# Hybrid decoder layer on eight cores: history chunks multiplied before their norm, and a new order in the last chunk

**Trace summary.** The page is one execution under the profiler, slowest core; times in us unless marked ns, Lnnn a source line. Parts: engine busy times, 40 slices in busy tenths (PEclk is TensorE's granted clock), DMA queues, the critical chain, the costliest instruction groups (busy, mean ns, idle before and its releaser), DMA issues. The chain is left out here.

```text
span 688.8 us, 13642 instructions; the slowest of 8 cores (676.9 to 688.8 us)
## 1 busy us (share of the span) xinstructions
PE 637.3 (93%) x5573; PEld 592.9 (86%) x5573; DVE 473.1 (69%) x754; ACT 381.5 (55%) x650; POOL 134.4 (20%) x200
## 2 busy tenths in 40 slices
PE   0899999999999999999996889999999999999994
PEld 0788989889898989877994666799999999999994
DVE  4859695969789595963781368487777777774432
ACT  4564937465575737472156477576555555554430
POOL 1451010202010010201010132023333333311121
PEclk9999999999999999999999799999999999999998
DMA  7560303040301304045959624455565655547511
GB/s 200 167 178 28 112 1 138 1 139 1 114 25 28 112 0 141 0 130 177 256 137 125 203 63 137 152 188 178 186 184 180 179 177 175 182 153 236 180 44 62
DMA packets 39446, 87.27 MB, mean 127 GB/s; under 512 B 7300, under 2 KB 19076, under 8 KB 39128
## 3 DMA queue, kind: packets, MB, share of 16 engines
q1 hardware_dynamic: 39384, 86.40, 42.0%
HBM read 76.84 MB, written 9.54 MB: 125 GB/s over the span
## 5 line engine op out<-in xcount | busy, mean ns | idle before, releaser
L1275 PE MATMUL ps<-h_hi,w_hi 128*128 128x256 f32 (+1 forms) x512 | 148.3, 290 | 12.6 <-DVE h_lo L794 6.3
L1275 PE MATMUL ps<-h_hi,s_hi 128*128 128x262 f32 x512 | 146.7, 286 | 2.4 <-DVE s_lo L806 2.4
L1277 PE MATMUL ps<-h_hi,w_lo 128*128 128x256 f32 (+1 forms) x512 | 146.1, 285 | 0.0
L1276 PE MATMUL ps<-h_lo,w_hi 128*128 128x256 f32 (+1 forms) x512 | 145.9, 285 | 0.0
L1277 PE MATMUL ps<-h_hi,s_lo 128*128 128x262 f32 x512 | 145.4, 284 | 0.0
L1276 PE MATMUL ps<-h_lo,s_hi 128*128 128x262 f32 x512 | 145.3, 284 | 0.0
L806 DVE TENSOR_TENSOR s_lo<-w_raw,s_hi 128x1024 fp32r<-128x1024 f32 x88 | 107.8, 1229 | 30.5 <-ACT s_hi L476 30.4
L476 ACT ACTIVATE s_hi<-w_raw 128x1024 fp32r<-128x1024 f32 x88 | 92.3, 1051 | 45.6 <-PE ps L1277 30.6
L1275 PEld LDWEIGHTS ps<-h_hi,w_hi 128*128 128x128 f32 x512 | 98.5, 192 | 16.1 <-DVE h_lo L794 7.3
L1276 PEld LDWEIGHTS ps<-h_lo,w_hi 128*128 128x128 f32 x512 | 99.3, 194 | 0.0
L1275 PEld LDWEIGHTS ps<-h_hi,s_hi 128*128 128x128 f32 x512 | 96.7, 189 | 2.8 <-issue 2.8
(11 more groups left out here) (185 smaller groups left out, 1195.8 us busy)
## 6 DMA issues: line engine op xcount, KB each, us to landing
w_raw<-in_w SPq DMA_DIRECT2D x100, 512.0 KB, 4.2
xT<-in_x_past SPq DMA_DIRECT2D x6, 1024.0 KB, 6.7
keys_of_window<-rot SPq DMA_DIRECT2D x7, 512.0 KB, 4.7
values_of_window<-vst SPq DMA_DIRECT2D x14, 256.0 KB, 5.0
vb<-values_of_window SPq DMA_DIRECT2D x17, 160.0 KB, 3.4
kf<-keys_of_window SPq DMA_DIRECT2D x5, 512.0 KB, 9.6
rope<-in_rope_past SPq DMA_DIRECT2D x7, 256.0 KB, 5.2
ks<-in_cache_k SPq DMA_DIRECT2D x4, 448.0 KB, 12.9
```

Of the source, the lines that this page charges most:

```text
L1275: e.matmul(out, st_hi, mv_hi, start=first, stop=False)
L1276: e.matmul(out, st_hi, mv_lo, start=False, stop=False)
L1277: return e.matmul(out, st_lo, mv_hi, start=False, stop=last)
```

**Starting point.**

- time, median of 3 runs: 691.28 us (686.73 to 691.92)
- profiled execution: time 690.61 us, span 688.8 us on the slowest core
- spans of the 8 cores: 676.9 to 688.8 us, granted TensorE clock 0.983 to 0.989

**Reference program.**

```python
def rmsnorm(x, g):
    return x * lax.rsqrt(jnp.mean(x * x, axis=-1, keepdims=True) + EPS) * g

h = rmsnorm(x, p['g_mix'])                       # D_MODEL = 1024
z = h @ p['w_in']
xa, ga, q, k, v = jnp.split(z, ...)              # 512 columns each
xa_ext = jnp.concatenate([conv_a_hist, xa], axis=1)
xa_c = causal_dwconv(xa_ext, conv_a_w, conv_a_b) # width 4
hs = rg_lru(xa_c, lru_h0, ...)                   # two sigmoid gates from block-diagonal products, then a scan
ya = hs * jax.nn.gelu(ga)
q, k = partial_rope(q, pos), partial_rope(k, pos)
yb = attend(q, k, v)                             # three dilated windows, up to 2048 keys back
x = x + jnp.concatenate([ya, yb], axis=-1) @ p['w_out']
h = rmsnorm(x, p['g_ffn'])
x = x + (jax.nn.gelu(causal_dwconv(h @ w_ffn_gate)) * (h @ w_ffn_up)) @ w_ffn_down
```

**Patch.** History chunks are no longer normed ahead of their products. `x` times the gain is split straight into `h_hi` and `h_lo`, and the reciprocal root is put in behind the products: on the recurrence input as it leaves PSUM (now VectorE, `take_xa`), on the keys by way of the rope table (`scale_table`), and on the values as a factor for each row (`rstd_v`), for which the mean square is also taken with rows on the partitions by two one-column products. The first chunk's `x` is split before it is squared, its first weight tile comes in halves, its mean square is taken after three weight tiles, and VectorE does what GpSimd did. More weight tiles are loaded ahead of the small loads. The last chunk is still normed; TensorE now does in it the recurrence input, values, gates, keys, queries and gate branch, and its recurrence ends before attention. Loads and stores move to match.

The diff, cut to its core:

```diff
+        sq_first = place("sq_first", at_r, [P, KD, C])
...
+            e.dma_start(gains[:], a["gains"]).then_inc(gains_loaded, 16)
             for i in range(4):
                 e.dma_start(xT[:, 2 * i:2 * i + 2, 0:C], a["x_past"][0, :, 2 * i:2 * i + 2]).then_inc(x0_loaded[i], 16)
-            load_w0(0)
-            e.dma_start(gains[:], a["gains"]).then_inc(gains_loaded, 16)
-            e.dma_start(lru_v[:], a["lru_v"]).then_inc(gains_loaded, 16)
-            for t in range(1, RAW):
+                if i in (1, 3):
+                    e.dma_start(w_raw0[0][:, khalf(i // 2)], a["w0"][0, :, khalf(i // 2)]).then_inc(w00_loaded[i // 2], 16)
+            for t in range(1, RAW + 3):
                 load_w0(t)
+            e.dma_start(lru_v[:], a["lru_v"]).then_inc(lru_loaded, 16)
...
+            for t in range(RAW + 3, 3 * JT):
+                load_w0(t)
+            load_rope(0)
+            load_x(1)
...
+            e.wait_ge(xa_done, JT * NC)
+            for j in range(JT):
+                e.dma_start(ks[:, j, 0:CACHED], a["cache_k"][:, j]).then_inc(smp_loaded, 16)
+            e.wait_ge(xa_out, 1)
+            e.dma_start(o["p_conv_a"], xe[:, :, C:C + HA]).then_inc(conv_stored, 16)
+            e.dma_start(o["s_conv_a"], xe[:, :, XW:XW + HA]).then_inc(conv_stored, 16)
+            for i in range(JT):
+                part = slice(2 * i, min(2 * i + 2, CACHED // P))
+                e.dma_start(vs[:, part], a["cache_v"][:, part]).then_inc(smp_loaded, 16)
...
+            for n in range(RAW, N_OWN - 1):
+                load_s(n)
...
+            load_s(N_OWN - 1)
...
             def root(c):
                 e.wait_ge(ms_done, c + 1)
-                if c:
-                    e.wait_ge(normed, KD * c)
-                e.activation(rstd[:, 0:cols(c)], ps[:, 3, 0:cols(c)], ACT.Sqrt, bias=eps[:, 0:1]).then_inc(root_done, 1)
+                if c >= 2:
+                    e.wait_ge(tabled, c - 1)
+                    e.wait_ge(xa_scaled, c - 1)
+                n, b = cols(c), ms_bank(c)
+                ins = e.activation(rstd[c % 2][:, 0:n], ps[:, b, 0:n], ACT.Sqrt, bias=eps[:, 0:1])
+                if c < LAST:
+                    ins = e.activation(rstd_v[c % 2][:], ps[:, b, C:C + 2], ACT.Sqrt, bias=eps[:, 0:1])
+                ins.then_inc(root_done, 1)
 
             def split_h(c):
 
+                if c == 1:
+                    e.wait_ge(w0_lo, 3 * JT - 1)
+                elif c < LAST:
+                    e.wait_ge(summed, 3 * c)
                 for k in range(KD):
-                    e.wait_ge(normed, KD * c + k + 1)
-                    e.activation(h_hi[c % 2][:, k, 0:cols(c)], xT[:, k, 0:cols(c)], ACT.Copy).then_inc(hi_done, 1)
+                    if c == LAST:
+                        e.wait_ge(normed, k + 1)
+                        e.activation(h_hi[c % 2][:, k], xT[:, k], ACT.Copy).then_inc(hi_done, 1)
+                    else:
+                        e.activation(h_hi[c % 2][:, k, 0:C], xT[:, k, 0:C], ACT.Copy, scale=gains[:, 0, k:k + 1]).then_inc(hi_done, 1)
...
+                if c < LAST:
+                    e.wait_ge(rstd_done, c + 1)
+                    e.activation(dst, src, ACT.Copy, scale=rstd_v[c % 2][:, m:m + 1]).then_inc(v_out, 1)
+                else:
+                    e.activation(dst, src, ACT.Copy).then_inc(v_out, 1)
...
+            e.wait_ge(gains_loaded, 16)
             for i in range(4):
                 e.wait_ge(x0_loaded[i], 16)
-                e.activation(sq[0][:, 2 * i:2 * i + 2, 0:C], xT[:, 2 * i:2 * i + 2, 0:C], ACT.Square).then_inc(sq0_done, 1)
-            split_w0(0)
-            root(0)
-            split_w0(1)
-            for k in range(KD):
-                e.wait_ge(normed, k + 1)
-                e.activation(h_hi[0][:, k, 0:C], xT[:, k, 0:C], ACT.Copy).then_inc(hi0_done, 1)
-                if k == 3:
-                    split_w0(2)
-            for t in range(3, 3 * JT):
+                for k in (2 * i, 2 * i + 1):
+                    e.activation(h_hi[0][:, k, 0:C], xT[:, k, 0:C], ACT.Copy, scale=gains[:, 0, k:k + 1]).then_inc(hi0_done, 1)
+                if i in (1, 3):
+                    e.wait_ge(w00_loaded[i // 2], 16)
+                    e.activation(w_hi[0][:, khalf(i // 2), 0:P], w_raw0[0][:, khalf(i // 2)], ACT.Copy).then_inc(w00_hi, 1)
+            for i in range(4):
+                e.activation(sq_first[:, 2 * i:2 * i + 2], xT[:, 2 * i:2 * i + 2, 0:C], ACT.Square).then_inc(sq0_done, 1)
+                if i == 1:
+                    split_w0(1)
...
+                    carry_xa(c)
+                if c + 1 < LAST:
+                    split_h(c + 1)
                 if c:
+                    tap0(c)
                     root_of_u(c - 1)
-                else:
-                    root(1)
                 split_xc(c)
-                if c:
-                    root(c + 1)
-                take_pair(2 * c, cols(c), (k_done, 2 * c + 1), 1.0)
-                split_h(c + 1)
-                if c < START:
-                    for m in range(2):
-                        take_v(c, m)
-                take_pair(2 * c + 1, cols(c), (k_done, 2 * c + 2), 1.0)
-                if c >= START:
-                    for m in range(2):
-                        take_v(c, m)
+                root(c + 1)
+                take_pair(2 * c, C, (k_done, 2 * c + 1), 1.0)
+                if c + 1 == LAST:
+                    split_h(LAST)
+                take_pair(2 * c + 1, C, (k_done, 2 * c + 2), 1.0)
+                for m in range(2):
+                    take_v(c, m)
...
             gates_r(LAST - 1)
             gates_i(LAST - 1)
             rate(LAST - 1)
             decay(LAST - 1)
+            root_of_u(LAST - 1)
+            take_xa()
+            tap0(LAST)
             take_v(LAST, 0)
-            root_of_u(LAST - 1)
             take_v(LAST, 1)
+            split_xc(LAST)
             take_v(LAST, 2)
+            gates_r(LAST)
+            split_s(0)
+            gates_i(LAST)
+            split_s(1)
+            rate(LAST)
+            decay(LAST)
+            split_s(2)
             take_pair(2 * LAST, W, (k_done, 2 * LAST + 1), 1.0)
-            split_s(0)
-            split_s(1)
+            root_of_u(LAST)
             take_pair(2 * LAST + 1, W, (k_done, 2 * LAST + 2), 1.0)
-            split_s(2)
             split_s(3)
             take_pair(2 * NC, W, (s_done, 2), -SCALE)
             split_s(4)
             split_s(5)
             take_pair(2 * NC + 1, W, (s_done, 4), -SCALE)
             split_s(6)
-            take_xa(LAST)
-            tap0(LAST)
-            split_s(7)
-            split_xc(LAST)
             for j in range(JT):
                 e.wait_ge(s_done, JT + j + 1)
                 e.activation(gl[:, j], ps[:, j, 0:W], ACT.Gelu_apprx_tanh).then_inc(gelu_done, 1)
-            gates_r(LAST)
-            gates_i(LAST)
-            rate(LAST)
+                if j == 0:
+                    split_s(7)
...
-                if i == 2:
-                    decay(LAST)
-                if i == 6:
-                    root_of_u(LAST)
-                if i == 10:
+                if i == 3:
...
+            def take_xa(c):
+                e.wait_ge(rstd_done, c + 1)
+                e.wait_ge(xa_done, JT * (c + 1))
+                if c:
+                    e.wait_ge(xa_carried, c)
+                e.tensor_tensor(xe[:, :, HA:HA + C], ps[:, 0:JT, 0:C], across(rstd[c % 2][:, 0:C], JT), ALU.mult).then_inc(xa_scaled, 1)
+
+            def scale_table(c):
+                e.wait_ge(rope_loaded[c % 2], 16 * (c // 2 + 1))
+                t = rope[c % 2][:, :, 0:C]
+                e.tensor_tensor(t, t, across(rstd[c % 2][:, 0:C], 2), ALU.mult).then_inc(tabled, 1)
 
             def norm(c):
                 n = cols(c)
                 e.wait_ge(rstd_done, c + 1)
                 for k in range(KD):
-                    e.scalar_tensor_tensor(out=xT[:, k, 0:n], in0=xT[:, k, 0:n], scalar=gains[:, 0, k:k + 1], in1=rstd[:, 0:n],
+                    e.scalar_tensor_tensor(out=xT[:, k, 0:n], in0=xT[:, k, 0:n], scalar=gains[:, 0, k:k + 1], in1=rstd[c % 2][:, 0:n],
                                            op0=ALU.mult, op1=ALU.mult).then_inc(normed, 1)
 
             def split_h(c):
-                n = cols(c)
-                e.wait_ge(hi_done, KD * c)
-                if c >= 2:
-                    e.wait_ge(v_done, 2 * (c - 1))
-                e.tensor_tensor(h_lo[c % 2][:, :, 0:n], xT[:, :, 0:n], h_hi[c % 2][:, :, 0:n].bitcast(F32), ALU.subtract).then_inc(lo_done, 1)
+                for k in range(KD):
+                    e.wait_ge(hi_done, KD * (c - 1) + k + 1)
+                    ins = e.scalar_tensor_tensor(out=h_lo[c % 2][:, k, 0:C], in0=xT[:, k, 0:C], scalar=gains[:, 0, k:k + 1],
+                                                 in1=h_hi[c % 2][:, k, 0:C].bitcast(F32), op0=ALU.mult, op1=ALU.subtract)
+                ins.then_inc(lo_done, 1)
...
+            e.wait_ge(gains_loaded, 16)
```

(171 more changed lines are left out.)

131 lines of the change are left out of this document (53 added, 78 removed).

**Outcome.** Run time went up by 2.4%.

The kernel became slower: 705.93 us median (703.85 to 721.59, 5 runs) against 691.28 us, ratio 1.0235 with a 95% interval of 1.0195 to 1.0275. The profiled execution took 705.93 us, the span of its slowest core is 704.1 us, and the granted TensorE clock of the cores is 0.968 to 0.975, against 0.983 to 0.989 before. Ratios and intervals leave out executions in which the cores of one die ran at a markedly lower granted clock, here the one of 721.59 us (0.93 on two cores).

What follows compares the result with a forecast made beforehand. TensorE, busy for 93% of the span, was taken as the limit, so only its idle stretches could be won. 691.3 - 6 (head) - 2.5 (history) - 4 (end) + 1 (late gates) = 679.8; 679 with the clock, range 671 to 687.

Steps and rivals of the forecast that it cites:

- VectorE about even, net gain 2.5: History chunks: about 5.5 us of h_lo waits goes, added products cost 3, VectorE's losses and gains about even; net gain 2.5.
- seven cost 3: History mean squares: two added one-column products each, at up to 0.4 us more per chunk, cost 3 us for seven.
- reordered loads neutral, gates 1 us late: Reordered loads taken as neutral; the recurrence, put in earlier, can make the last chunk's gates late, 1 us back.
- The case named as the strongest way to the other side: Last chunk: long VectorE and ScalarE chain, weights queued around key loads; TensorE stalls 12 us, head returns 2: 695 us.
- Head: gain 6: Start: first product at 12 us, from 18.11; chunk 1's x squared near 40, from 45.77; gain 6 us.
- End: gain 4: Entry to attention: last chunk's gates and the second mask's wait for a state store move ahead; gain about 4 us.

**Why the prediction was wrong.**

The forecast was 679 us, 12 us faster; the measured 705.93 us lies far outside of 671 to 687, on the other side. The gains that were named were there in part. What failed were two steps that had been set to zero, and a third whose gain was lost again within the same stretch. Times of a stage are means over the eight cores of a trace.

**Main cause.** The change lost 8.4 us in the history chunks and 15.1 us in the last chunk, by the order of work and not by its amount. In the history the sums of squares of the next chunk had been moved behind the gated input of the last one, into a ring through ScalarE and VectorE. With that one step of VectorE moved back, and nothing else, the kernel took 692.05 us, ratio to before 1.0018, from 1.0235; of this gain 11.4 us are in the history and 2.4 in the last chunk. In the last chunk 3.6 MB of cached keys and values were issued ahead of the eight streamed weight tiles, behind which they had stood before. With these loads spread over the attention loop as well, the kernel took 683.38 us, ratio 0.9912, and the last chunk 8.5 us less; with ScalarE's order in the last chunk also edited, 680.4 us, ratio 0.9888, and 2.7 us less. So all three edits together turn the loss into a gain, and the last chunk is still 1.5 us longer than before (93.5 to 92.0).

**History: "VectorE about even, net gain 2.5".** The prediction set the work that VectorE loses equal to what it gains, and so gave the change there no cost. This step failed. The amount was indeed about even: per chunk VectorE lost the norm (3.3 us) and gained the scaled eviction (1.2), the scaled rope table (0.7) and 1.0 in the low part of h, which is now eight instructions. But its place was not weighed. The sums (2.4), the low part of h with a wait for ScalarE (0.6), eviction and table had come to stand between decay and the rotated keys, where the norm had stood before. That stretch then held 27.7 us, about 23.5 before, behind 8.65 us of idleness. It is part of a ring: rotated keys, eviction of keys and values, both sigmoids, square, rate and decay (12.5 us of ScalarE), and VectorE again. Its turn took 40.0 to 40.4 us for five of the six chunks on the slowest core, over the 38.5 us that a chunk took before, so TensorE waited, up to 2.4 us a chunk and 8.7 us in all, for the values' eviction. The six chunks took 238.3 us instead of 229.9, where 2.5 less was forecast. With the sums moved into the idle time it takes 226.9 us, 3.0 less than before, so TensorE's own work allows the gain that was forecast.

**One-column products: "seven cost 3".** The prediction charged 3 us for the two one-column products that each of seven mean squares gained. About right. From the start of a mean square to the second product of the values took 0.67 us before (127.57 to 128.24) and 1.11 after (127.04 to 128.15), at a granted clock of 1.00: 0.44 us a chunk, 3.1 for seven. With them all in place and the sums moved the history still ran faster than before.

**Last chunk: "reordered loads neutral, gates 1 us late".** The prediction took the reordered loads and stores as free and allowed 1 us for late gates. This step failed: the stage took 15.1 us more. The case named as the strongest way to the other side (weights late behind other loads, a stall of 12 us) comes near to what happened: four waits for streamed weights, 16.8 us together. It was given far too little weight, a chance of 0.04 for a kernel slower by over 1%. The first tile was split 16.9 us after its issue; ScalarE stood for 13.4 us before it, with the second gate, rate and decay behind that split in its order, so the recurrence was late too, and the fourth split, behind the recurrence's root, was ready 9.0 us after TensorE wanted it. With ScalarE's order alone edited (gate, rate and decay ahead of the splits, the root behind the fourth) the kernel took 701.01 us and this stage 101.7 us instead of 107.1. Moving the cache loads only behind the first four tiles gave 711.74 us: the wait went to the fifth tile and the eighth. They had to leave the chunk. That case blamed the loads of keys of the attention windows; those stayed where they were, and the stage still got shorter by 8.5 us when the cache loads went (104.7 to 96.2). No run moved the loads of keys, so whether they cost anything is not shown.

**Clock.** A stall was paid a second time. These are 10 us stretches of TensorE in the changed kernel: length, busy us (and instructions), granted clock, DMA share, GB/s.

```profile
40.00:50.00 10.00, 1.27 (x4) 0.63 0.36 91
50.00:60.00 10.00, 10.00 (x39) 0.86 0.35 106
...
140.00:150.00 10.00, 7.60 (x52) 0.83 0.28 105
...
350.00:360.00 10.00, 5.17 (x25) 0.66 0.89 309
...
370.00:380.00 10.00, 4.72 (x21) 0.51 0.98 306
380.00:390.00 10.00, 6.99 (x43) 0.84 0.08 32
```

These are the first products of two streamed tiles, the fourth and the fifth:

```profile
375.28 0.56 PE L1335 MATMUL ps<-h_hi,s_hi 128*128 128x262 f32 x1 [8.95 <-DVE s_lo L858]
...
381.10 0.36 PE L1335 MATMUL ps<-h_hi,s_hi 128*128 128x262 f32 x1 [0.33 <-DVE s_lo L858]
```

After a stall the granted clock had fallen toward the lower of its two levels (0.5, 1.2 GHz), and the first products behind it ran at that: the first product of a streamed tile took 0.56 us behind the 9.0 us wait, and 0.36 us behind one of 0.3. The Trainium skill, "TensorE: Matmul & The Clock Gate", Part 1, says that the idle state is the throttled one and that activity releases it; the trace agrees, with 0.51 around the longest wait. But a stall is not all that lowers the clock here: with sums and cache loads moved, the slowest core was granted 0.81 from 310 to 320 us with TensorE busy for all of it and no wait ahead; the runs do not show why.

**Head: gain 6.** The prediction expected the first product at 12 us, from 18.11, and all of that lead kept. It was 0.7 us to the root of chunk 1 on the slowest core, 0.2 in the mean. The first product started at 10.80 us, even before the forecast 12. The prediction had named the condition, that chunk 1's x must come earlier too, and put its squaring near 40, from 45.77; it was 42.79, 3.0 us earlier where about 6 was wanted. Half of these 3.0 us went on the way from there: VectorE began to add up the squares at 46.27, behind a weight split and the scaling of the rope table, and was done at 48.67. TensorE, done with its eight tiles 10.4 us sooner, waited all of that and then ran the mean square in 1.22 us at the lower clock (0.70 before). A lead at the front of a stage is worth what its last input allows. No run undid this wait; it is read from the trace.

**End: gain 4.** The prediction moved the gates and the wait for a state store away from the entry to attention. Right in direction, and too small. From the first transposition of attention to the end took 310.9 us before and 304.0 after, 6.9 less, and 302.4 to 305.0 with the edits above. On the slowest core the wait for probabilities fell from 4.6 to 0.8 us and the second mask's wait for a store from 9.48 to 0.20 us; the granted clock, 0.83 to 0.88 from 380 to 410 us before, was 1.00 from 400 us on after. No run took these apart.

**What to carry to other kernels.**

When work is moved on an engine that is not the bottleneck, write down the ring that runs through it from one turn of the loop to the next, and keep out of it everything that can run where the engine idles: 2.4 us of sums in the wrong place cost the history its gain although VectorE was busy only 66% of the span. What counts is the length of the ring's stretch, here 27.7 us of VectorE and 12.5 of ScalarE against 37.6 us that TensorE needs for a chunk. A large load that can wait belongs behind the last load that cannot; moving it behind the first few only moves the stall. Where two engines' orders cross (a weight split between the steps of a recurrence), one late transfer delays both chains.

**What the runs showed of the hardware.**

How long a load took went with what had been issued ahead of it on the same queue: the first of the 512 KB weight tiles was split 16.9 us after issue behind eight cache loads (16.3 with the sums moved) and 4.8 us after it without them, and ScalarE was waiting for it each time. The Trainium skill, "DMA: Bandwidth & Descriptors", Queues, rings and completion order, says that on each DMA engine descriptors are taken in ring order though completions need not come in order; these times are in line with the first part, and no run here shows the second.
